# Attention gates copied raw out of PSUM, sigmoids applied later, and three reorderings of the attention steps

## The diff under test

The gates of piece 19 and of the eight pieces beside attention are copied raw, and their sigmoids are applied in place on ScalarE during the up projection. The transposed result goes to bank 1 in place of bank 0, and half a piece now opens every attention step (before, the first step of blocks 1 to 3 did its whole piece after the transposes). ScalarE forms the next high part at the start of a step and copies the gate between two pairs of exponentials. The rounds of the key search begin at piece 8 in place of 12: before piece 20 the search now does 16, 16 and 4 rounds for blocks 1, 2 and 3, before it 16, 12 and 0.

```diff
@@ ScalarE
             for i in range(N_AHEAD):
...
-                    s.activation(gates[:, i - G_PIECE, :], ps[:, i % 2, :], ACT.Sigmoid).then_inc(evac_act, 1)
+                    s.activation(gates[:, i - G_PIECE, :], ps[:, i % 2, :],
+                                 ACT.Sigmoid if i - G_PIECE < FIRST_RAW else ACT.Copy).then_inc(evac_act, 1)
...
             for a, (t, g) in enumerate(attn):
+                i = N_AHEAD + a
+                hi_part(i + 3)
                 if g == 0 and t >= 1:
                     keep_y(t - 1)
...
                 if a + 1 < len(attn):
-                    exps(a + 1)
-                i = N_AHEAD + a
-                hi_part(i + 3)
+                    exps(a + 1, 0, 2)
                 act.wait_ge(piece_done, i + 1)
-                s.activation(gates[:, i - G_PIECE, :], ps[:, 0, :], ACT.Sigmoid).then_inc(evac_act, 1)
+                s.activation(gates[:, i - G_PIECE, :], ps[:, 0, :], ACT.Copy).then_inc(evac_act, 1)
+                if a + 1 < len(attn):
+                    exps(a + 1, 2, 4)
+            def squash(i):
+                s.activation(gates[:, i, :], gates[:, i, :], ACT.Sigmoid).then_inc(evac_act, 1)
...
+            squash(KC)
             for m in range(N_UP):
                 hi_part(N_PROJ + m + 3)
+                if m + 1 < N_UP:
+                    squash(KC + m + 1)
+                if m == 0:
+                    for i in range(FIRST_RAW, KC):
+                        squash(i)
@@ VectorE
-                if 12 <= i < 16:
-                    topk(1, 4 * (i - 12), 4 * (i - 11))
-                if 16 <= i < 20:
-                    topk(2, 3 * (i - 16), 3 * (i - 15))
+                if 8 <= i < 12:
+                    topk(1, 2 * (i - 8), 2 * (i - 7))
+                if 12 <= i < 14:
+                    topk(1, 4 * (i - 10), 4 * (i - 9))
+                if 14 <= i < 18:
+                    topk(2, 4 * (i - 14), 4 * (i - 13))
+                if 18 <= i < 20:
+                    topk(3, 2 * (i - 18), 2 * (i - 17))
             for a, (t, g) in enumerate(attn):
                 if a + 1 < len(attn):
                     mask_logits(a + 1)
-                if a < 1:
-                    topk(2, 12, 16)
-                if 1 <= a < 5:
-                    topk(3, 4 * (a - 1), 4 * a)
                 lo_part(N_AHEAD + a + 3)
+                if a < 5:
+                    topk(3, (4, 7, 9, 12, 14)[a], (7, 9, 12, 14, 16)[a])
...
+                dve.wait_ge(evac_act, gate_step(KC + m))
@@ TensorE
                 if g == 0 and t >= 1 and kb == 0:
-                    pe.wait_ge(y_norm, t)
+                    pe.wait_ge(y_kept, t)
...
             def turn_y(t):
                 pe.wait_ge(y_norm, t + 1)
-                pe.wait_ge(evac_act, N_AHEAD - U_PIECE + 2 * t + 2)
                 for c in range(4):
-                    last = nc.tensor.transpose(ps[:, 0, c * P:(c + 1) * P], yN[:, c * P:(c + 1) * P], ident[:])
+                    last = nc.tensor.transpose(ps[:, 1, c * P:(c + 1) * P], yN[:, c * P:(c + 1) * P], ident[:])
...
-                with_y = g == 0 and t >= 1
-                if with_y:
+                piece_part(a, 0, KC // 2)
+                if g == 0 and t >= 1:
                     turn_y(t - 1)
-                else:
-                    piece_part(a, 0, KC // 2)
...
-                piece_part(a, 0 if with_y else KC // 2, KC)
+                piece_part(a, KC // 2, KC)
                 weigh(a, blocks_to[a + 1] - 1)
```

More of the change, by code:

```diff
@@ L416, in hybrid_block, with gate_step @@
         FIRST_LOGITS = N_AHEAD - 4
+        FIRST_RAW = FIRST_LOGITS + 3 - G_PIECE
+        def gate_step(i):
+            return (N_PROJ - U_PIECE) + [*range(KC, KC + 2), *range(FIRST_RAW, KC), *range(KC + 2, 2 * KC)].index(i) + 1
         def selected(t):
@@ L829, in relus, with exps @@
                 s.activation(prob[:, 0, :, 0:P * (t + 1)], ps[:, 2:6, 0:P * (t + 1)], ACT.Relu).then_inc(relu_done, 1)
-            def exps(a):
+            def exps(a, j0=0, j1=4):
                 t, g = attn[a]
-                act.wait_ge(nmax_ready, a + 1)
-                for j in range(4):
+                if j0 == 0:
+                    act.wait_ge(nmax_ready, a + 1)
+                for j in range(j0, j1):
                     last = s.activation(prob[:, a % 2, j, 0:P * (t + 1)], prob[:, a % 2, j, 0:P * (t + 1)], ACT.Exp,
                                         bias=nmax[:, a % 2, j:j + 1], accum_out=psumx[:, t % 2, 4 * g + j:4 * g + j + 1])
-                last.then_inc(exp_done, 1)
+                if j1 == 4:
+                    last.then_inc(exp_done, 1)
             for i in range(N_AHEAD):
@@ L852, in keep_y @@
                 act.wait_ge(y_turned, t + 1)
-                s.activation(yT[:, :, t * P:(t + 1) * P], ps[:, 0, :].rearrange("p (c n) -> p c n", c=4), ACT.Copy)\
+                s.activation(yT[:, :, t * P:(t + 1) * P], ps[:, 1, :].rearrange("p (c n) -> p c n", c=4), ACT.Copy)\
                  .then_inc(y_kept, 1)
             for a, (t, g) in enumerate(attn):
+                i = N_AHEAD + a
+                hi_part(i + 3)
                 if g == 0 and t >= 1:
@@ L864, in _ @@
                 if a + 1 < len(attn):
-                    exps(a + 1)
-                i = N_AHEAD + a
-                hi_part(i + 3)
+                    exps(a + 1, 0, 2)
                 act.wait_ge(piece_done, i + 1)
-                s.activation(gates[:, i - G_PIECE, :], ps[:, 0, :], ACT.Sigmoid).then_inc(evac_act, 1)
+                s.activation(gates[:, i - G_PIECE, :], ps[:, 0, :], ACT.Copy).then_inc(evac_act, 1)
[3 more added lines that the diff above has]
+                s.activation(gates[:, i, :], gates[:, i, :], ACT.Sigmoid).then_inc(evac_act, 1)
+            act.wait_ge(evac_act, N_PROJ - U_PIECE)
             act.wait_ge(y_kept, NT - 1)
@@ L876, in _ @@
             act.wait_ge(y_turned, NT)
-            s.activation(xTh[:, 0:4, T - P:], ps[:, 0, :].rearrange("p (c n) -> p c n", c=4), ACT.Copy).then_inc(y_hi, 1)
+            s.activation(xTh[:, 0:4, T - P:], ps[:, 1, :].rearrange("p (c n) -> p c n", c=4), ACT.Copy).then_inc(y_hi, 1)
+            squash(KC)
             for m in range(N_UP):
                 hi_part(N_PROJ + m + 3)
+                if m + 1 < N_UP:
[3 more added lines that the diff above has]
+                        squash(i)
                 act.wait_ge(mix_sum, m + 1)
@@ L1185, in _ @@
             dve.wait_ge(y_hi, 2)
-            v_.tensor_tensor(xTl[:, 0:4, T - P:], ps[:, 0, :].rearrange("p (c n) -> p c n", c=4),
+            v_.tensor_tensor(xTl[:, 0:4, T - P:], ps[:, 1, :].rearrange("p (c n) -> p c n", c=4),
                              xTh[:, 0:4, T - P:].bitcast(F32), ALU.subtract).then_inc(y_lo, 1)
@@ L1193, in _ @@
                 b = 2 * (m % 2)
+                dve.wait_ge(evac_act, gate_step(KC + m))
+                if m >= FIRST_RAW:
+                    dve.wait_ge(evac_act, gate_step(m))
                 v_.tensor_tensor(t_at[:], ps[:, b, :], gates[:, m, :], ALU.mult).then_inc(gated_a, 1)
@@ L1550, in piece_part @@
                     pe.wait_ge(evac_act, i - U_PIECE)
-                    if g == 0 and t >= 1:
-                        pe.wait_ge(y_kept, t)
                 wh, wl = split_piece(whi, i), split_piece(wlo, i)
@@ L1588, in _ @@
             pe.wait_ge(y_lo, 2)
+            pe.wait_ge(evac_act, N_PROJ - U_PIECE)
             for m in range(N_UP):
```

## The program it belongs to

```python
h = rmsnorm(x, norm_mix[l])
proj = h @ w_in[l]
q, k, v, iq, ik, iw, u, ga, gp = split_columns(proj)
...
# one block of 128 queries
rel = jax.nn.relu(jnp.einsum('bqhd,bsd->bqhs', iqb.astype(f32), ikf))
score = jnp.einsum('bqh,bqhs->bqs', iwb.astype(f32), rel)
score = jnp.where(causal[None], score, NEG_INF)
_, sel = lax.top_k(score, n_keys)          # n_keys = 128
...
p = jax.nn.softmax(logits, axis=-1)
return jnp.einsum('bqhk,bqkd->bqhd', p, vs).astype(q.dtype)
...
mixed = (jax.nn.sigmoid(ga) * (y_attn @ w_attn_up[l])
         + jax.nn.sigmoid(gp) * (y_pool @ w_pool_up[l]))
x = x + mixed @ w_out[l]
# then the expert network on rmsnorm(x), and a last rmsnorm
```

## Where the time went without the edit

| | |
|---|---|
| median of 3 runs | 1534.48 us (1533.58 to 1537.26) |
| profiled execution, its span | 1531.44 us, 1529.5 us |
| busy in the span: TensorE, VectorE, ScalarE | 96%, 80%, 67% |
| TensorE busy in 130 to 140, 140 to 150, 150 to 155, 155 to 165 us | 8.92, 6.15, 5.00, 7.24 us |
| TensorE busy in 165 to 190, 190 to 215, 215 to 242 us | 23.01, 22.90, 23.69 us |
| TensorE busy in 430 to 1500 us (experts) | 1066.86 of 1070 us |
| VectorE busy in 100 to 150 us | 47.8 of 50 us |
| table load of ScalarE, sigmoid from PSUM | 1.28 us, 0.60 us |
| one search round over 256, 384, 512 keys | about 0.97, 1.25, 1.51 us |

### Profiler output for the unedited kernel

How to read it: one execution, slowest core, us unless ns; L and a number is a source line. 1 busy time by engine, 2 the same in 40 slices (tenths; PEclk the granted TensorE clock), 3 DMA queues, 4 the chain that set the end, 5 groups by cost and what they waited for, 6 DMA issues and landing times.

```text
span 1529.5 us, 19673 instructions
## 1 busy us (share of the span) xinstructions
PE 1470.8 (96%) x6888; PEld 1058.4 (69%) x6888; DVE 1218.4 (80%) x890; ACT 1027.6 (67%) x797; POOL 338.4 (22%) x297
## 2 busy tenths in 40 slices
PE   7998899996999999999999999999999999999996
PEld 5776777874676666766666676666766666666664
DVE  5589945549788888888888888888888888888885
ACT  4244663225677777777777777777777777777773
POOL 2060000007332223222222122222222222222111
PEclk9999999997999999999999999999999999999997
DMA  7222113448899999999999999999999999999943
GB/s 252 88 79 67 55 55 111 165 162 302 342 393 379 385 378 375 375 372 379 381 380 372 382 378 379 381 382 377 372 372 377 381 382 377 381 376 377 378 174 135
DMA packets 102383, 466.73 MB, mean 305 GB/s; under 512 B 14240, under 2 KB 16800, under 8 KB 69584
## 3 DMA queue, kind: packets, MB, share of 16 engines
q1 hardware_dynamic: 92128, 439.01, 74.8%
q0 software_dynamic: 10224, 27.30, 7.3%
HBM read 447.08 MB, written 19.20 MB: 305 GB/s over the span
## 4 chain that ended last, share of the span: by engine, by line
PE 87%; DVE 7%; ACT 2%; issue 2%; DMA 2%; SPq 0%; POOL 0%; DVEq 0%; ACTq 0%; POOLq 0%
PE ps L1448 27%; PE ps L1450 26%; PE ps L1449 26%; PE ps L1706 1%; PE ps L1723 1%; PE ps L1714 1%; DVE score L1097 1%; DVE score L1115 1%; DVE top L1113 1%; DVE wlo L1040 1%; PE ps L1532 1%; DMA wraw<-in_w_in_dram 1%; ACT whi L807 1%; ACT prob L835 1%; DMA late_dram<-xy,y_tab 0%
## 5 line engine op out<-in xcount | busy, mean ns | idle before, releaser
L1300 DVE TENSOR_TENSOR lo<-raw,hi 128x2048 fp32r<-128x2048 f32 x384 | 874.1, 2290 | 164.0 <-ACT hi L918 163.9
L918 ACT ACTIVATE hi<-raw 128x2048 fp32r<-128x2048 f32 x384 | 735.7, 1916 | 197.0 <-PE ps L1450 196.9
L1448 PE MATMUL ps<-hi,xeh 128*96 128x512 f32 x1024 | 407.9, 398 | 1.1 <-DVE lo L1300 1.1
L1450 PE MATMUL ps<-hi,xel 128*96 128x512 f32 x1024 | 403.1, 394 | 0.0
L1449 PE MATMUL ps<-lo,xeh 128*96 128x512 f32 x1024 | 402.7, 393 | 0.0
L1448 PEld LDWEIGHTS ps<-hi,xeh 128*96 128x96 f32 x1024 | 165.7, 162 | 81.5 <-DVE lo L1300 13.6
L1450 PEld LDWEIGHTS ps<-hi,xel 128*96 128x96 f32 x1024 | 165.8, 162 | 71.8
L1449 PEld LDWEIGHTS ps<-lo,xeh 128*96 128x96 f32 x1024 | 165.9, 162 | 67.1
L1448 PE MATMUL ps<-hi,aTh 128*96 128x512 f32 x512 | 203.9, 398 | 3.1 <-DVE aTl L1319 3.1
L1450 PE MATMUL ps<-hi,aTl 128*96 128x512 f32 x512 | 202.0, 394 | 0.0
L1449 PE MATMUL ps<-lo,aTh 128*96 128x512 f32 x512 | 200.9, 392 | 0.0
(11 more groups left out here) (235 smaller groups left out, 1351.6 us busy)
## 6 DMA issues: line engine op xcount, KB each, us to landing
raw<-in_w_gate_up_dram SPq DMA_DIRECT2D x256, 1024.0 KB, 8.3
raw<-in_w_down_dram SPq DMA_DIRECT2D x128, 1024.0 KB, 8.2
wraw<-in_w_in_dram SPq DMA_DIRECT2D x6, 2048.0 KB, 8.6
wraw<-in_w_out_dram SPq DMA_DIRECT2D x2, 2048.0 KB, 8.0
gates<-in_x_dram SPq DMA_DIRECT2D x4, 512.0 KB, 4.7
wraw<-in_w_in_dram SPq DMA_DIRECT2D x2, 1024.0 KB, 9.9
wraw<-in_w_attn_up_dram SPq DMA_DIRECT2D x2, 1024.0 KB, 5.1
wraw<-in_w_pool_up_dram SPq DMA_DIRECT2D x2, 1024.0 KB, 7.4
```

Source lines behind the costliest of these rows:

```text
L918: s.activation(hi[:, half_of(off), :], raw[:, slot_of(off), :], ACT.Copy).then_inc(ehi_done, 1)
L1300: v_.tensor_tensor(lo[:, half_of(off), :], raw[:, slot_of(off), :], hi[:, half_of(off), :].bitcast(F32), ALU.subtract).then_inc(elo_done, 1)
L1448: m_(o, ah, bh, start=start, stop=False)
L1450: return m_(o, al, bh, start=False, stop=stop)
```

## A guess before measuring

The prediction took TensorE, nearly always busy before and after 130 to 242 us, to move the end one for one. Waits of 6.1 us removed less 2.5 us lost gave about 3.6 us gained: 1531 us, range 1525 to 1537.

## Measured

The edit hardly moved the run time (-0.3%).

The changed kernel takes 1529.58 us (median of 13 runs, 1525.78 to 1531.03), the kernel before 1533.66 us (13 runs, 1530.94 to 1537.26): ratio 0.997, 95% interval 0.9963 to 0.9978, so 4.1 us less.

A forecast was written before the change was run, and what follows sets the result against it.

The forecast's parts named there:

- The sum: TensorE, 130 to 242 us: 6.1 us of waits vanish, 2.5 us are lost at piece 21, about 3.6 us gained.
- The start of VectorE's second mask: VectorE, ahead of piece 21: the second mask starts 5.7 us later, near 149.3 us instead of 143.50.
- the terms given for the delay: VectorE ahead of the second mask: 11 us of added search rounds, of which 5.8 us fall into waits for ScalarE.
- the eight search rounds moved forward: VectorE ahead of the second mask: six of eight rounds moved earlier (5.8 us) fall into waits for ScalarE.
- the feared slowing of these rounds: VectorE, 92 to 104 us: search rounds could be slowed beside GpSimd, by 3 us or more.
- the moved sigmoids cost nothing: Up projection: the sigmoids moved there cost nothing, as ScalarE idles 3.9 us in each step, against 0.6 us.
- The other fear: TensorE before piece 20: idle time grows from 1.1 to about 3 us and could bring the lower clock, 2.5 to 5 us.
- the reason given for the vanished waits: Attention steps: half a piece (2.7 us) before the transposes removes the result's waits of 2.46, 1.44 and 1.55 us.
- The reason given for the gate's wait of 0.7 us: TensorE's wait of 0.69 us for a gate eviction goes, because no table load of 1.28 us stands before it.

## Afterwards

### Why the prediction was right, and where it was not

The main cause of the 4.1 us: TensorE waits less between 130 us and the up projection, 9.4 us instead of 15.2, while behind it its waits are the same in both kernels (16.5 and 16.7 us listed from 242 to 430 us). What goes are the three waits for the normalized attention result (5.5 us) and a wait of 0.7 us for a gate; what comes is a later mask on VectorE for the second attention step, behind which the next piece starts 2.7 us later. Over the nine kernels that were run the time follows these waits: 18.9 us of waits took 1537.8 us, 13.7 to 15.2 took 1533.1 to 1534.3, 12.1 took 1532.7, and 9.4 to 10.6 took 1528.5 to 1530.5. The parts that bring it are ScalarE's new order together with either the half piece or the thinner search, as shown below.

- The sum was right. It set 6.1 us of vanished waits (5.5 for the result, 0.7 for a gate) against 2.5 us of delay at piece 21, the second piece beside attention; measured were the same waits gone and 2.7 us (152.51 against 149.79). The forecast of 3.6 us stands beside 3.4 us at the start of the up projection and 4.1 us in the medians.
- The start of VectorE's second mask was met, forecast at 149.3 us and measured at 149.36, but partly by luck: the terms given for the delay, 11 us of added rounds less 5.8 us, make 5.2 and not the 5.7 us stated, and 5.9 was measured. The trace has what the sum left out: a pass of 0.36 us that closes block 2's search, now ahead of the mask, and a low part of 1.57 instead of 1.22 us. Of the eight search rounds moved forward six did fall into waits for ScalarE as forecast. They took their usual 0.97 to 0.99 us, also beside GpSimd, so the feared slowing of these rounds didn't occur.
- That the moved sigmoids cost nothing held: an up projection step takes 5.44 us before and after, and ScalarE still idles 3.3 us in it.
- The other fear, the lower clock at piece 20, the first piece beside attention, did occur: 3.08 us of idle time, then a matmul every 0.43 us, and the first half of the piece took 4.45 instead of 2.86 us. It cost nothing at the end: VectorE, busy without a gap, reached the second mask only at 149.36 us, and TensorE still waited 1.5 us for it behind the piece.
- The step that failed is the reason given for the vanished waits: that they "disappear, because half a piece now stands between the logits and the transposes". With the half piece added alone to the kernel before, the time rose to 1537.8 us: the half piece needs bank 0, which takes every piece's product and whose gate eviction stood behind the exponentials, a high part and a table load, and TensorE waited 13.7 us for the gate in seven places; in the kernel before it waited 5.5 us for the result in three places and 4.5 us for the gate in two. With the half piece alone taken out of the change the time was 1530.5 us, only one wait of 1.2 us being back. The reason given for the gate's wait of 0.7 us, that no table load stands before the eviction any more, failed too: with the loads put back it stayed away, and with ScalarE's old order put back, without loads, 0.5 us of it returned.
- What the runs showed in its place: the gain needs two things. One is that little is lost to a late result at blocks 1 and 2: a half piece in front of it or fewer search rounds ahead of it will do. With either one left out the time stayed at the change's (1530.5 us without the half piece, 1528.5 us with the old search, where a wait of 3.2 us was left and piece 21 started 5.9 us earlier). With both put back TensorE waited 7.3 us at block 1 and 1.4 us at block 2, and the time was 1533.5 us, that of the kernel before. The third of the waits, 1.55 us at block 3, went with ScalarE's new order alone. The other is that ScalarE frees the gate bank early: with only its old order put back (all four exponentials and the next high part ahead of the gate's copy) the change took 1532.7 us, 2 to 3 us more, with intervals that just touch. ScalarE's new order alone, without the first condition, was worth 1 us or nothing (1533.1 us). That the forecast had the right total without these conditions is luck as far as this step goes.
- The raw gates, the part named first in the change, are worth little in it: with sigmoids and their table loads back at the eviction the time was 1530.4 us and the up projection started 0.7 us later, because a load of 1.28 us fits into ScalarE's wait for the piece (1.7 to 2.6 us in most steps). Only piece 21, where ScalarE is on the path, started 1.3 us later. They may well matter where ScalarE keeps its old order: with the half piece in place TensorE then waited 13.7 us for gates with the loads and 3.4 us without them. These two kernels differ in the search as well, so this isn't shown by itself.

Whether the new placing of the search is worth anything beside the half piece stays open, and neither it nor the raw gates were tried alone on the kernel before: with the old rounds the changed kernel took 1528.5 us (ratio to the kernel before 0.9935 to 0.9971, the change 0.9963 to 0.9978), which neither shows a gain nor a loss.

### What to carry to other kernels

Work put in front of a wait hides it only if that work can start: look for what its own buffer waits for, and at how far in front of the eviction the engine that frees it has other work. When several edits go in together, leave each one out and also try it alone; two that replace each other look worthless singly when left out, and the one that needs another looks harmful when added alone. Where one engine's work and waits outside a stretch stay as they were, the sum of its waits within the stretch is a good guide to the time: here it put nine kernels nearly in their order.

### What the runs showed of the hardware

The spread between runs of one program goes with the clock of TensorE. In 67 runs of the kernel before, the nine with a mean granted clock of 0.982 averaged 1536.5 us, the 28 with 0.985 averaged 1533.5 us. Within the traces the clock fell from 2.4 to 1.2 GHz (0.50 in the windows) around waits of TensorE, but the length of a wait alone didn't tell whether, when and for how long. In the kernel before, behind a wait of 3.85 us for a gate, piece 21 ran at half pace from its first matmul, for 5 us; with the half piece added alone a wait of 3.88 us at the same place left nearly three matmuls at full pace and then 3.3 us at half pace. A wait of 2.46 us for the result in the kernel before didn't lower it. The wait of 2.5 us for the up projection's operands did in the profile of the change, and that of 2.4 us didn't in the profile of before. With the old search put back into the change it stayed down for 9 us (162.0 to 171.3, mean 0.50) after a wait of 3.2 us, although TensorE was busy all that time, with transposes and short products first and then matmuls of 512 columns. The Trainium skill, page "TensorE: Matmul & The Clock Gate", section "HAM oscillation — how this bites in real kernels", tells that waits between groups of matmuls put the engine back to its half rate; the 0.50 behind the wait of 7.34 us for the result, in the change with old search and without the half piece, agrees.

A change of ScalarE's table costs one load of 1.28 us here and no more: in the kernel before with the half piece added, ScalarE's high part ends at 159.35 us, the load starts at 159.37 and the sigmoid behind it at 160.66. The Trainium skill, page "ScalarE: Activation LUTs", section "What ACT_TABLE_LOAD costs", gives about 1283 ns for the load, which agrees, and a drain of about 1380 ns more for each switch, which these rows don't show; the measurement decides.
